# Reordering the delta rule's steps on VectorE and ScalarE: col, the u_inv turn, the solve's last turn, the Silu of v

## The diff under test

For heads 2 to 7 VectorE builds `col` at t = 12 and no longer at t = 10, and ScalarE takes its exponential at t = 13. For heads 0 and 1 the product of v and beta comes one step earlier, ahead of `col`; the Silu of v moves ahead of the squares of k, and head 1 turns its k one step earlier. The turn of `t_inv` into `u_inv` is split in two halves, at steps 4 and 6 of the inversion. The solve's last turn moves from entry 39 to entry 40 of the solve's step list. Head 0 turns `u_base` two steps later, and the key taps of head 2's third piece follow their projection by 3, 4 and 5 steps.

```diff
@@ -101,9 +101,10 @@
 
 
 T_K, T_V, T_ROWS, T_GRAM, T_BASE, T_BACK, T_INV = 2, 10, 14, 17, 19, 42, 68
-SOLVE_STEPS = (31, 32, 33, 34, 35, 38, 39)
+SOLVE_STEPS = (31, 32, 33, 34, 35, 38, 40)
 SILU_K, SILU_V, SILU_Q = -7, (-1, 1), 6
 FRONT, BACK, INVERT = (7, 5), (5, 3), (2, 0)
+KEYS_FRONT = (7, 4)
 BETA = 44
 C_FIRST, C_STEP = 84, 6
 
@@ -425,12 +426,16 @@
 
             return (FRONT[h], BACK[h], INVERT[h]) if h < len(FRONT) else (0, 0, 0)
 
+        def keys_at(h):
+
+            return T_K + (KEYS_FRONT[h] if h < len(KEYS_FRONT) else 0)
+
         def pe_delta(pe, h, t):
             front, back, invert = late(h)
 
             kh, n_T = kT[:, h % 4], n_both[h % 2]
             after = min(h + 1, HB - 1)
-            if t == T_K + front:
+            if t == keys_at(h):
                 wait(pe, silu, h, 1)
                 if h:
                     wait(pe, T["n_made"], h - 1, 2)
@@ -683,14 +688,14 @@
                 if half:
                     last.then_inc(silu.sem, 1)
             for half in range(2):
-                if t != (T_K + front + 4 if front else SILU_V[half]):
+                if t != (keys_at(h) + 1 if front else SILU_V[half]):
                     continue
                 act.wait_ge(taps, TAPS * (2 * h + 1) + QTAPS * (2 + half))
                 x = vT[:, L // 2 * half:L // 2 * half + L // 2]
                 last = nc.scalar.activation(x, x, ACT.Silu)
                 if half:
                     last.then_inc(silu.sem, 1)
-            if t == T_K + front:
+            if t == keys_at(h):
                 for b in range(2):
                     wait(act, T["k_turned"], h, b + 1)
                     if h >= 3:
@@ -711,6 +716,7 @@
             if t == T_V + front:
                 wait(act, T["k_ss"], h, 1)
                 nc.scalar.activation(k_ss[:, h], k_ss[:, h], ACT.Ln, bias=eps[:]).then_inc(T["k_ln"].sem, 1)
+            if t == T_V + (front or 3):
                 wait(act, T["k_cols"], h, 1)
                 nc.scalar.activation(cold[:, h], col[:, h, 0:3:2], ACT.Exp).then_inc(T["k_exp"].sem, 1)
             if T_ROWS + front <= t < T_ROWS + front + 2:
@@ -853,7 +859,19 @@
         def dve_delta(v, h, t):
             front, back, invert = late(h)
             n_T = n_both[h % 2]
-            if t == T_V + front:
+            def times_beta(b):
+
+                wait(v, T["v_turned"], h, b + 1)
+                if h >= 3:
+                    wait(v, C["neg_r"], h - 3, NC - 1)
+                nc.vector.tensor_tensor(vb[h % 3][:, 4 * b:4 * b + 4], both(b),
+                                        beta[:, h, 4 * b:4 * b + 4].unsqueeze(2).to_broadcast([P, 4, P]),
+                                        ALU.mult).then_inc(T["vb"].sem, 1)
+
+            if front and t == T_V + front:
+                times_beta(0)
+                times_beta(1)
+            if t == T_V + (front or 2):
                 wait(v, T["k_ln"], h, 1)
                 v.wait_ge(decay_set, 1)
                 nc.vector.scalar_tensor_tensor(col[:, h, 0], k_ss[:, h], -0.5, gcb[:, h], ALU.mult, ALU.add)
@@ -861,14 +879,8 @@
                 nc.vector.scalar_tensor_tensor(col[:, h, 2], k_ss[:, h], -0.5, gend[:, h], ALU.mult,
                                                ALU.add).then_inc(T["k_cols"].sem, 1)
             for b in range(2):
-                if t != T_V + (front + 1 if front else 2 + b):
-                    continue
-                wait(v, T["v_turned"], h, b + 1)
-                if h >= 3:
-                    wait(v, C["neg_r"], h - 3, NC - 1)
-                nc.vector.tensor_tensor(vb[h % 3][:, 4 * b:4 * b + 4], both(b),
-                                        beta[:, h, 4 * b:4 * b + 4].unsqueeze(2).to_broadcast([P, 4, P]),
-                                        ALU.mult).then_inc(T["vb"].sem, 1)
+                if not front and t == T_V + 2 + b:
+                    times_beta(b)
             if T_ROWS + front <= t < T_ROWS + front + 2:
                 b = t - T_ROWS - front
                 wait(v, T["k_cols"], h, 1)
@@ -909,13 +921,13 @@
                     nc.vector.memset(base[:, 0:SUB * SUB:SUB + 1], 1.0).then_inc(T["solve"].sem, 1)
             def turn_blocks(dst, src):
 
-                return nc.vector.transpose(dst[:].rearrange("p c n -> p (c n)"), src[:].rearrange("p c n -> p (c n)"))
-
-            if t == (T_INV - 12 if h else T_INV - 2):
+                return nc.vector.transpose(dst.rearrange("p c n -> p (c n)"), src.rearrange("p c n -> p (c n)"))
+
+            if t == (T_INV - 12 if h else T_INV):
                 v.wait_ge(base_back, 16 * NB * (h + 1))
                 if h:
                     wait(v, T["w64"], h - 1, 1)
-                turn_blocks(t_inv, u_base).then_inc(T["t_ev"].sem, 1)
+                turn_blocks(t_inv[:], u_base[:]).then_inc(T["t_ev"].sem, 1)
             if t == T_INV + invert + 2:
                 wait(v, T["w16"], h, 1)
                 if h:
@@ -945,7 +957,9 @@
                 wait(v, T["t16"], h, 1)
                 if h >= 2:
                     wait(v, C["v_mm"], h - 2, NC)
-                turn_blocks(u_inv[h % 2], t_inv).then_inc(T["u32_ev"].sem, 1)
+                turn_blocks(u_inv[h % 2][:, :NC // 2], t_inv[:, :NC // 2])
+            if t == T_INV + invert + 6:
+                turn_blocks(u_inv[h % 2][:, NC // 2:], t_inv[:, NC // 2:]).then_inc(T["u32_ev"].sem, 1)
 
         def dve_chain(v, h, t):
             c, n = divmod(t - C_FIRST, C_STEP)
@@ -1073,6 +1087,8 @@
 
                 tap_steps = {"k": (-14, -14, -13, -4, -4, -2, 8, 8, 8), "v": (-6, -6, -5, -4, -2, -2, 1, 2, 3), "q": (3, 4, 5)}[cut.kind]
                 tap_steps = [last + x for x in tap_steps]
+                if cut.kind == "k" and cut.index == 2:
+                    tap_steps[2 * QTAPS:] = [last + x for x in (3, 4, 5)]
                 if cut.kind != "q" and cut.index == 0:
                     tap_steps = [first + j for first in {"k": (KT + 1, 3 * KT + 1, 5 * KT + 1), "v": (5 * KT + 4, 5 * KT + 7, 6 * KT + 2)}[cut.kind] for j in range(QTAPS)]
                 for i, at in enumerate(tap_steps):
```

## What the kernel has to compute

```
k, v = silu(causal_conv(h @ w_in)); k = l2norm(k)      # width 4
A = strict_tril((beta k) k^T * decay);  T = (A + I)^-1
u = T @ (beta v);  w = T @ (beta k * exp(gc))
for each chunk:
    v_new = u_c - w_c @ S
    S = S * exp(g_last) + (k_c * exp(g_last - gc))^T @ v_new
```

## Where the time went without the edit

| | |
|---|---|
| median time of 3 executions | 792.3 us (788.11 to 853.02) |
| profiled execution, own time | 770.8 us |
| its span, slowest core | 768.6 us (cores 754.1 to 768.6) |
| TensorE matmuls busy | 728.5 us, 95% |
| TensorE weight loads busy | 686.4 us, 89% |
| VectorE busy | 376.0 us, 49% |
| ScalarE busy | 294.1 us, 38% |
| GpSimd busy | 31.2 us, 4% |
| mean granted clock of the eight cores | 0.980 to 0.997 |

### Profiler output for the unedited kernel

The page is one execution under the profiler, slowest core; times in us unless marked ns, Lnnn a source line. Parts: engine busy times, 40 slices in busy tenths (PEclk is TensorE's granted clock), DMA queues, the critical chain, the costliest instruction groups (busy, mean ns, idle before and its releaser), DMA issues. The chain is left out here.

```text
span 768.6 us, 16571 instructions; the slowest of 8 cores (754.1 to 768.6 us)
## 1 busy us (share of the span) xinstructions
PE 728.5 (95%) x6850; PEld 686.4 (89%) x6850; DVE 376.0 (49%) x998; ACT 294.1 (38%) x740; POOL 31.2 (4%) x18
## 2 busy tenths in 40 slices
PE   8999988999999999999998999989999999999996
PEld 7789887989889888989988999888898999999996
DVE  2766677668676767777663431036133313222101
ACT  3746462645546373645522322132433323000111
POOL 0011101020111102010000000000000000000000
PEclk9999989999999999999999999999999999999999
DMA  8401020211111111202333426799733586888880
GB/s 251 154 2 55 8 89 10 63 31 27 47 37 58 37 62 36 63 11 64 102 91 86 124 83 191 209 336 335 275 102 111 175 290 204 292 292 293 294 278 29
DMA packets 48739, 101.77 MB, mean 132 GB/s; under 512 B 22292, under 2 KB 26776, under 8 KB 48024
## 3 DMA queue, kind: packets, MB, share of 16 engines
q1 hardware_dynamic: 48088, 98.16, 40.7%
q10 hardware_dynamic: 576, 2.54, 0.8%
HBM read 94.01 MB, written 6.67 MB: 131 GB/s over the span
## 5 line engine op out<-in xcount | busy, mean ns | idle before, releaser
L321 PE MATMUL ps<-hT_hi,w_lo 128*128 128x342 f32 (+3 forms) x576 | 205.0, 356 | 0.9 <-DVE hT_lo L796 0.8
L322 PE MATMUL ps<-hT_lo,w_hi 128*128 128x342 f32 (+3 forms) x576 | 184.0, 319 | 0.0
L323 PE MATMUL ps<-hT_hi,w_hi 128*128 128x342 f32 (+3 forms) x576 | 183.7, 319 | 0.0
L321 PEld LDWEIGHTS ps<-hT_hi,w_lo 128*128 128x128 f32 x576 | 110.2, 191 | 4.8 <-issue 1.4
L322 PEld LDWEIGHTS ps<-hT_lo,w_hi 128*128 128x128 f32 x576 | 110.6, 192 | 0.7
L323 PEld LDWEIGHTS ps<-hT_hi,w_hi 128*128 128x128 f32 x576 | 110.1, 191 | 0.0
L753 ACT ACTIVATE v_dec<-ps,cold 128x128 f32<-128x128 f32 x64 | 23.5, 368 | 80.2 <-PE ps L543 80.2
L851 DVE SCALAR_TENSOR_TENSOR kT<-raw,kept,kT 128x324 f32<-128x324 f32 (+2 forms) x72 | 45.8, 637 | 15.5 <-ACT raw L674 14.0
L761 POOL TENSOR_TENSOR w_lo<-ring_a,w_hi 128x1024 fp32r<-128x1024 f32 x12 | 28.7, 2388 | 252.1 <-ACT w_hi L607 252.1
L851 DVE SCALAR_TENSOR_TENSOR vT<-raw,kept,vT 128x324 f32<-128x324 f32 (+2 forms) x63 | 35.3, 570 | 5.2 <-ACT raw L674 4.0
L1650 PE MATMUL ps<-h,kT 128*128 128x130 f32 x320 | 37.6, 274 | 0.0
(11 more groups left out here) (319 smaller groups left out, 1304.7 us busy)
## 6 DMA issues: line engine op xcount, KB each, us to landing
kT<-in_w SPq DMA_DIRECT2D x49, 512.0 KB, 4.7
ring_c<-in_w SPq DMA_DIRECT2D x48, 512.0 KB, 4.7
ring_a<-in_w SPq DMA_DIRECT2D x40, 512.0 KB, 4.5
vT<-in_w SPq DMA_DIRECT2D x13, 512.0 KB, 4.6
x_buf<-in_x SPq DMA_DIRECT2D x3, 1368.0 KB, 15.4
bias<-in_bias SPq DMA_DIRECT2D x2, 960.0 KB, 22.1
bias<-in_bias ACTq DMA_DIRECT2D x2, 960.0 KB, 8.5
out_K<-stage SPq DMA_DIRECT2D x6, 171.0 KB, 4.0
```

Of the source, the lines that this page charges most:

```text
L321: nc.tensor.matmul(out, w_l, x_h, start=start, stop=False)
L322: nc.tensor.matmul(out, w_h, x_l, start=False, stop=False)
L323: return nc.tensor.matmul(out, w_h, x_h, start=False, stop=stop)
```

## Timing with the edit

The changed kernel took 802.9 us (median of 15 executions, 781.65 to 833.92) where the kernel before took 789.5 us (15 executions, 766.65 to 853.02). So the kernel became slower; whether by more than 2% the interval leaves open. The median core took 761.2 us before (42 spans, from executions beside the experiments) and 773.2 us after (90 spans).

What follows compares the result with a forecast made beforehand. The prediction took TensorE, busy 95% of the span, as the bound; gains of 4.5 us (state, neg_r), 2.5 us (Silu) and 1 us (clock) made 8 us, or 1%, giving 784 us, from 772 to 794 us.

Steps and rivals of the forecast that it cites:

- TensorE bounds the stage: In the delta-rule stage, projection matmuls nearly fill TensorE, busy 95% of the span; only its idle time there can be won.
- 1 us back: Around head 1's Silu wait: if idle time led to the 0.68 clock costing 3.2 us, about 1 us returns.
- VectorE's and ScalarE's work stays the same: Across the change: VectorE's and ScalarE's work is unchanged to within one extra transpose instruction per head.
- a third of the waits for state and neg_r: TensorE's waits of 8.6 us for state and 5.8 us for neg_r: about a third, 4.5 us, would be gained.
- putting the Silu of v ahead of the squares: Head 1: the earlier Silu removes most of a 3.3 us TensorE wait, say 2.5 us.
- The rival that the prediction named: Heads 0 and 1: later squares delay the inverse; a second clock drop adds about 6 us, 798 us; over 2% slower: 0.05.

## Afterwards

### Why the prediction was wrong

The prediction was 784 us, a gain of 1% from TensorE's waits; the kernel became 2.05% slower (1.37 to 2.73%).

**The main cause.** Moving the exponential of col from t = 10 to t = 13 let ScalarE's w_hi copy go ahead of it, and GpSimd's w_lo subtraction, which waits for w_hi and not for col, start before VectorE's col. The first col instruction then ended with w_lo (241.32 against 241.30 us) and took 2.05 us, not 0.16. vb and the rows came later, and TensorE, which in heads 2 to 6 waits for both, stood idle some 2.3 us each time (11.8 us in six places, 0.2 of them in the sixth). Holding GpSimd back until col was made brought the median core from 773.2 us (776.5 us in a second measurement) to 758.1 us; moving the exponential alone, in the kernel before, took it from 761.2 to 778.1 us. This is shown from both sides.

The Trainium skill, "SBUF — State Buffer", section "Who interferes with whom", says that a VectorE instruction with two inputs in SBUF contends with a GpSimd instruction that reads SBUF, and that the one issued second blocks until the first is done. The trace agrees: col reads k_ss and gcb, both in SBUF, and waited out the rest of w_lo, 2.03 us from 239.27 to 241.30. vb has one input in PSUM; with GpSimd held back it ran beside w_lo and kept its 1.28 us.

**Where the loss went.** The gaps cost twice. It shows best in the stretch from head 2's first col instruction to head 7's, which took 216.1 us before. Measured beside the kernel with the gaps filled, the changed kernel took 232.5 us for it (median of eight cores). Filling the gaps with matmuls of no use, with col as late as before, brought it to 222.8 us: 9.7 us were the clock of 1.2 GHz after the gaps, and the median core fell by 9.6 us (776.5 to 766.9 us). With GpSimd held back it took 213.3 us (on another chip), 9.5 us less again, near the 9.4 us by which TensorE's wait for vb fell (11.8 to 2.4 us): that is the idle time itself. The rest of the change set about 3 us against this (216.1 to 213.3 us; 761.2 to 758.1 us for the median core, where the ratio does not show a gain beyond its interval).

**Point by point.**

- That TensorE bounds the stage and that its idle time decides was right. The prediction left open whether idle time leads to the lower clock; behind the gaps of heads 2 to 6 it does, as the filled gaps show. But the clock was counted only on the side of the gain, 1 us back, and took 9.6 us.
- The step that failed is the sentence that VectorE's and ScalarE's work stays the same. The prediction does not mention that col's exponential moves on ScalarE; that ScalarE's wait for col had also kept w_hi and w_lo behind col was not looked at, and GpSimd, at 4% of the span, was in no term of the sum. In its place col took 2.05 us for 0.16 us, and TensorE waited 11.8 us for vb where it had waited 1.0 us.
- The prediction took a third of the waits for state and neg_r, 4.5 us, as gain. With GpSimd held back, on core 1 from 130 to 400 us, the wait for state fell from 7.9 to 4.8 us and that for neg_r (2.9 us) was gone, while that for vb rose from 1.0 to 2.4 us: 4.6 us in all. With col and its exponential in their old place and the rest of the change kept, the three waits also came to 4.6 us less (5.4, 0.8 and 1.0 us). So the size came out, but in part by luck: moving col, which was counted among the sources, added nothing. What the halved turn and the solve's last turn gave singly, no run separates.
- It also took 2.5 us as gain for putting the Silu of v ahead of the squares. That wait, 3.8 us, went, but heads 0 and 1 then waited for the next thing: from 60 to 130 us TensorE's waits were 8.0 us before and 7.2 us after on core 1 (2.7 us for col, 2.5 for e_own, 1.8 for u_inv and 0.2 for n_T), and 7.0 and 7.6 us on core 3.
- The part of the change that is named first, col behind the state, was worth nothing that these runs show: with col back in its old place the kernel was as fast (756.8 us) as with col behind the state and GpSimd held back (758.1 us).
- The rival that the prediction named, late squares and a second drop of the clock in heads 0 and 1 to 798 us, came in part, and by another way than the squares, as far as the rows below show.

Windows before on core 3 (us, busy of PE, PEld, DVE, ACT, POOL, then PEclk, DMA share, GB/s):

```profile
125.00:130.00 5.00, 4.50 (x84) 3.93 (x83) 2.81 (x6) 0.36 (x1) 2.37 (x1) 1.00 0.16 26
130.00:135.00 5.00, 3.75 (x47) 3.12 (x46) 4.51 (x17) 2.18 (x6) 0.00 (x0) 1.00 0.01 2
```

and after on core 3:

```profile
125.00:130.00 5.00, 5.00 (x57) 4.08 (x57) 3.01 (x13) 1.22 (x3) 0.00 (x0) 0.50 0.00 0
130.00:135.00 5.00, 5.00 (x31) 4.51 (x31) 1.42 (x7) 1.19 (x4) 0.00 (x0) 0.50 0.00 0
```

The clock fell to 1.2 GHz a second time there. From 50 to 145 us the half-clock time (the length of each window of 5 us times 2 (1 - granted clock), summed) was 0 to 10.3 us on the eight cores before and 6.8 to 20.5 us after, so the 1 us of clock that was to come back did not. Right ahead of the drop TensorE waited 2.29 us for u_inv in head 0, on core 3, where it had waited 0.50 us before. GpSimd, VectorE and TensorE after, core 3:

```profile
119.52 2.36 POOL L767 TENSOR_TENSOR w_lo<-ring_a,w_hi 128x1024 fp32r<-128x1024 f32 x1 [34.04 <-ACT w_hi L612]
```

```profile
119.84 0.71 DVE L924 STREAM_TRANSPOSE u_inv<-t_inv 128x512 f32<-128x512 f32 x1
120.48 1.78 DVE L857 SCALAR_TENSOR_TENSOR kT<-raw,kept,kT 128x352 f32<-128x352 f32 x1
122.18 0.70 DVE L924 STREAM_TRANSPOSE u_inv<-t_inv 128x512 f32<-128x512 f32 x1
```

```profile
122.94 0.69 PE L500 MATMUL ps<-t_inv,n_T 32*32 32x32 f32 x32 [2.29 <-DVE u_inv L924]
```

A tap of head 2's keys, which the change moves, now stands between the two halves of the u_inv turn and beside w_lo. It reads raw and kT, and took 1.78 us, where before three such taps took 1.82 us behind the turn. So it looks like what happened to col, a second time. On the eight cores the wait was 1.78 to 2.31 us; the five with 2.29 us or more had a drop of over 10 us there, of the other three one had it. No run put the taps or the whole turn back, so this is read from the order in the trace and not shown by an experiment.

It is not the main loss: with col and its exponential put back the half-clock time from 50 to 145 us was the same (6.8 to 20.5 us), and the median core took 756.8 us. Head 2's first col instruction then came at 154.9 us, against 152.3 us before at the same step (medians of eight cores whose ranges overlap): some 2.6 us lost, where 3.5 us were to be gained (2.5 by the Silu, 1 by the clock).

### What to carry to other kernels

A wait can hold an order that nothing in the program asks for. Before moving one, list what stands behind it on its engine, which other engines that work starts, and whether their new place overlaps short instructions on the path. An instruction that becomes ten times longer in the trace with the same shape points to another engine: look for one whose instruction ends at the same moment. And where TensorE is the bound, count a gap of 2 us as about double, once for itself and once for the clock that may follow (here 9.5 and 9.7 us for five gaps).

### What the runs showed of the hardware

- A VectorE instruction of 128x8 with two inputs in SBUF took 2.05 to 2.30 us (1.67 us in one place) in place of 0.16 us beside a GpSimd subtraction of 128x1024 in SBUF, and ended 0.01 to 0.04 us after it in each of heads 2 to 6 on all eight cores. vb, 1.28 us for two, with one input in PSUM, did not become longer beside it. A convolution tap of 128x352, about 0.6 us, took 1.28 to 1.79 us beside that subtraction.
- Behind a gap of 2.3 us on TensorE the granted clock stood at 0.50 for about 3.4 us in the place shown, and for about twice that in others (on core 3 from 298 to 304 us). It did not happen at each gap: with the same five gaps on all cores, the half-clock time of the changed kernel from 145 to 400 us lay between 6.8 and 23.9 us in one execution, and between 17.0 and 23.9 us in another. With the gaps filled it was 0.
- 17 matmuls of fp32 operands, 128x128 by 128 columns, appeared as 34 records in 3.96 us, two each, about 0.11 us from one start to the next.
